# Weights of one of two expert lanes issued from GpSimd instead of SyncE

## The edit

GpSimd issues the loads of lane 1 in the rounds, with its own waits for the release of each half; SyncE issues those of lane 0. The first loads of lane 1 in a layer stay with SyncE and signal semaphores of their own, on which GpSimd waits before its first load. VectorE and ScalarE now share one counter that only marks passes.

```diff
+        z_early = {name: sem(f"back_{name}_early") for name in ("gate", "up", "down")}
-        ve_pass = sem("ve_pass")
-        sc_pass = sem("sc_pass")
+        ve_pass = sc_pass = sem("ve_sc_pass")
...
-                        e.dma_start(back[:, UNIT_ROOM[(name, n)], :, :], weights(name, n, bass.ds(l * NE + NE - 1, 1))).then_inc(z_full[s], 16)
+                        e.dma_start(back[:, UNIT_ROOM[(name, n)], :, :], weights(name, n, bass.ds(l * NE + NE - 1, 1))).then_inc(z_early[name], 16)
...
                 def part_of(name, k):
                     front = bass.ds(l * NE + entry(0, k, 0, NE - 1), 1)
-                    last = bass.ds(l * NE + entry(1, k, 0, NE - 1), 1)
                     new_front = entry(2, k, 0, 1)
-                    new_last = entry(3, k, 0, 1)
                     for n in range(2):
                         s = BLOCK_SLOT[(name, n)]
                         read = {"gate": (gate_read, gate_full), "up": (up_read, up_full), "down": dn_full}[name][n]
                         hold(read, base + k + 1)
                         e.dma_start(ring[:, s, :, :], weights(name, n, front), cond=new_front).then_inc(b_full[s], 16)
-                        e.dma_start(back[:, UNIT_ROOM[(name, n)], :, :], weights(name, n, last), cond=new_last).then_inc(z_full[s], 16)
...
+                def part_of(name, k):                      # GpSimd
+                    last = bass.ds(l * NE + pl.value_load(ctl[0:1, bass.ds(2 + MAXROUND + k, 1)], min_val=0, max_val=NE - 1), 1)
+                    new_last = pl.value_load(ctl[0:1, bass.ds(2 + 3 * MAXROUND + k, 1)], min_val=0, max_val=1)
+                    for n in range(2):
+                        s = BLOCK_SLOT[(name, n)]
+                        read = {"gate": (gate_read, gate_full), "up": (up_read, up_full), "down": dn_full}[name][n]
+                        pl.wait_ge(read, base + k + 1)
+                        pl.sem_inc(pool_pass, 1)
+                        src = {"gate": wg, "up": wu, "down": wd}[name][:, last, n, :, :].rearrange("p l c n -> p (l c) n")
+                        pl.dma_start(back[:, UNIT_ROOM[(name, n)], :, :], src, cond=new_last).then_inc(z_full[s], 16)
+
+                for name in ("gate", "up", "down"):
+                    pl.wait_ge(z_early[name], 32 * (l + 1))
+                    pl.sem_inc(pool_pass, 1)
+                    if name != "down":
+                        part_of(name, 0)
                 with pl.Fori(0, mid) as k:
                     pl.wait_ge(xe_turned, base + k + 1 + 1)
                     pl.sem_inc(pool_pass, 1)
                     rows_of(k + 1)
+                    part_of("gate", k + 1)
+                    part_of("down", k)
+                    part_of("up", k + 1)
+                part_of("down", mid)
...
-                    pe.wait_ge(z_full[s], 16 * (base + l + k + 2))
+                    pe.wait_ge(z_full[s], 16 * (base + k + 1))
```

More of the change, by code:

```diff
@@ L684, in _ @@
                         hold(b_full[BLOCK_SLOT[(name, n)]], 16 * (base + l + 1))
-                        hold(z_full[BLOCK_SLOT[(name, n)]], 16 * (base + l + 1))
                     if name != "down":
@@ L739, in _ @@
                 pl.dma_start(ygd[n * P:(n + 1) * P, :], zero).then_inc(y_zeroed, 16)
+            wg = a["w_exp_gate"].rearrange("l e (k c p) f -> p (l e) k c f", p=P, c=4)
+            wu = a["w_exp_up"].rearrange("l e (k c p) f -> p (l e) k c f", p=P, c=4)
+            wd = a["w_exp_down"].rearrange("l e (c p) (k n) -> p (l e) k c n", p=P, n=512)
             with pl.Fori(0, DEPTH) as l:
```

## What the kernel has to compute

```python
gates = jnp.sum(jax.nn.one_hot(sel_i, N_EXPERTS) * w[..., None], axis=1)   # top 2 of the best group
y = jnp.zeros_like(x)                                                       # x: (544, 1024)
for e in range(N_EXPERTS):                                                  # 16
    h = jax.nn.silu(x @ w_exp_gate[e]) * (x @ w_exp_up[e])                  # (1024, 512) each
    y = y + gates[:, e:e + 1] * (h @ w_exp_down[e])                         # (512, 1024)
```

## Where the time went without the edit

| | |
|---|---|
| median of three runs | 1642.64 us (1641.89 to 1647.93) |
| the profiled execution's own time | 1645.16 us |
| its span | 1643.3 us |
| TensorE matmul busy | 1448.0 us (88%) |
| VectorE busy | 583.0 us (35%) |
| ScalarE busy | 275.2 us (17%) |
| GpSimd busy | 90.4 us (5%) |
| SyncE's queue (q1) | 279.56 MB, 46.6% of 16 engines' span |
| GpSimd's queue (q0, software) | 25.69 MB, 4.2% |
| ScalarE's queue (q10) | 18.49 MB, 2.9% |

### One profiled run, no edit

The page is one execution under the profiler, slowest core; times in us unless marked ns, Lnnn a source line. Parts: engine busy times, 40 slices in busy tenths (PEclk is TensorE's granted clock), DMA queues, the critical chain, the costliest instruction groups (busy, mean ns, idle before and its releaser), DMA issues.

```text
span 1643.3 us, 21243 instructions
## 1 busy us (share of the span) xinstructions
PE 1448.0 (88%) x6922; PEld 746.0 (45%) x6922; DVE 583.0 (35%) x1173; ACT 275.2 (17%) x671; POOL 90.4 (5%) x128
## 2 busy tenths in 40 slices
PE   4999898897899999894989999979978999867688
PEld 1588446455343433331447864555543333322234
DVE  5057674334311111014520858643361111001056
ACT  2201244201201001000121012431021100000012
POOL 2000000000000000003000000010000000000110
PEclk9999999998999999996999999989989999999889
DMA  9412111343299989997031320014434899999921
GB/s 292 158 51 94 65 52 55 129 167 132 78 337 391 365 323 370 408 409 301 1 119 52 104 106 21 32 55 152 157 119 152 295 315 359 407 407 405 339 73 55
DMA packets 156874, 324.71 MB, mean 198 GB/s; under 512 B 11548, under 2 KB 14164, under 8 KB 156796
## 3 DMA queue, kind: packets, MB, share of 16 engines
q1 hardware_dynamic: 142410, 279.56, 46.6%
q0 software_dynamic: 7104, 25.69, 4.2%
q10 hardware_dynamic: 7282, 18.49, 2.9%
HBM read 427.52 MB, written 28.32 MB: 277 GB/s over the span
## 4 chain that ended last, share of the span: by engine, by line
issue 51%; PE 33%; SPq 6%; DMA 4%; POOL 3%; DVE 2%; ACT 1%; DVEq 0%; POOLq 0%; ACTq 0%
PE psum L1226 16%; PE psum L1253 8%; PE psum L1286 4%; SPq L680 3%; SPq L679 2%; POOL rr L724 2%; DMA region<-in_w_exp_up_dram 2%; PE psum L1207 1%; SPq L667 1%; PE psum L1168 1%; PE psum L1227 1%; DMA region<-in_w_exp_down_dram 1%; ACT xT L1506 1%; POOL region L776 1%; DMA xT<-mixed_rows,seat 1%
## 5 line engine op out<-in xcount | busy, mean ns | idle before, releaser
L1226 PE MATMUL psum<-ring,xT 128*64 128x512 f32 x800 | 359.9, 602 | 35.0 <-ACT xT L1506 15.2
L1227 PE MATMUL psum<-region,xT 128*64 128x512 f32 x800 | 360.6, 603 | 0.0
L1226 PEld LDWEIGHTS psum<-ring,xT 128*64 128x64 f32 x800 | 108.1, 139 | 249.9 <-issue 249.9
L1253 PE MATMUL psum<-ring,region 128*64 128x512 f32 x400 | 178.2, 597 | 13.4 <-DMA region<-in_w_exp_down_dram 6.4
L1254 PE MATMUL psum<-region 128*64 128x512 f32 x400 | 178.4, 597 | 0.0
L879 PE MATMUL psum<-xT,ring 128*128 128x272 f32 x768 | 176.5, 393 | 0.0
L879 PEld LDWEIGHTS psum<-xT,ring 128*128 128x128 f32 x768 | 145.8, 190 | 30.1
L938 PE MATMUL psum<-ring,xT 128*128 128x512 f32 (+1 forms) x288 | 135.9, 616 | 7.2 <-DVE region L1693 7.2
L2037 DVE COPY region<-psum 128x512 f32<-128x512 f32 x25 | 17.3, 692 | 351.2 <-PE psum L1254 351.2
L1286 PE MATMUL psum<-ring,xT 128*128 128x512 f32 x256 | 117.4, 617 | 1.5 <-issue 1.5
L1253 PEld LDWEIGHTS psum<-ring,region 128*64 128x64 f32 x400 | 54.4, 138 | 122.7 <-issue 122.7
(11 more groups left out here) (266 smaller groups left out, 1535.3 us busy)
## 6 DMA issues: line engine op xcount, KB each, us to landing
region<-in_w_exp_gate_dram SPq DMA_DIRECT2D x54, 1024.0 KB
ring<-in_w_exp_gate_dram SPq DMA_DIRECT2D x54, 1024.0 KB
region<-in_w_exp_up_dram SPq DMA_DIRECT2D x54, 1024.0 KB
ring<-in_w_exp_up_dram SPq DMA_DIRECT2D x54, 1024.0 KB
ring<-in_w_exp_down_dram SPq DMA_DIRECT2D x54, 1024.0 KB
region<-in_w_exp_down_dram SPq DMA_DIRECT2D x54, 1024.0 KB
ring<-in_w_in_dram SPq DMA_DIRECT2D x24, 1024.0 KB, 8.1
expert_results<-region ACTq DMA_DIRECT2D x25, 512.0 KB, 6.2
```

The costliest lines, as they stand in the source:

```text
L1226: pe.matmul(bank[b][front, :], xeT[:, kc, front], ring[:, BLOCK_SLOT[u], kc % 4, :], start=kc == 0, stop=kc == KC - 1)
L1227: m = pe.matmul(bank[b][last, :], xeT[:, kc, last], back[:, UNIT_ROOM[u], kc % 4, :], start=kc == 0, stop=kc == KC - 1)
L1253: pe.matmul(bank[5 + n][front, :], hT[:, q, front], ring[:, BLOCK_SLOT[u], q, :], start=q == 0, stop=q == 3)
```

## Measured

The edit cost 0.76% of the run time.

The changed kernel takes 1656.04 us (median of 7 runs, 1650.72 to 1661.26) against 1643.25 us for the kernel before (7 runs). The ratio is 1.0076, with a 95% interval of 1.0053 to 1.0099: slower by three quarters of a per cent. The profiled execution has a span of 1654.0 us against 1643.3 us, so 10.7 us have to be found.

The account below looks back on a forecast made before the run. The prediction took TensorE to pace the even rounds and a DMA saturated at 407 GB/s to bound the tails. Its terms, minus 0 to 5 and plus 0 to 8 us, led to 1645 us, range 1628 to 1670.

Parts of the forecast that it names:

- likeliest case: Whole kernel: time within 0.5% of the kernel before, chance 0.43; faster by over 0.5% had 0.24, slower 0.33.
- the prediction's own terms: Whole kernel: minus 0 to 5 us from the tails, plus 0 to 8 us of costs.
- The change removes no byte, so the tail keeps its length.: Expert rounds' tail: DMA flat at 407 GB/s, same bytes and release points; another issuer wins perhaps 0 to 5 us.
- SyncE's issue of 0.08 us: SyncE's queue: an issue taking 0.08 us when idle takes 2.2 us in the tail, a sign that transfers bound it.
- the 26 us it named: Second layer's tail: about 26 us lost against a full stage, with the first layer's 7 us all that order could win.
- The gather may come late by 1 us in some tail rounds, since it queues behind 2 MB of weights.: GpSimd's next-row gather: queues behind up to 2 MB, about 10 us at half rate, with a whole round to land.
- GpSimd needs 1 to 2 us for a load of 1 MB.: GpSimd's issuing of loads: 6 to 12 us of a 22.85 us round on an otherwise idle engine.
- The strongest way to a slower kernel: Software queue: lower rate or late descriptors stretch the saturated stretches by a tenth, giving about 1665 us.
- the 240 us named: Saturated DMA stretches of the kernel: some 240 us in all, which a slower software queue would stretch by a tenth.

## Looking back

### Why the forecast of the size was nearly right and its likeliest case wrong

The prediction was 1645 us, with 1628 to 1670 us as the range and "within half a per cent" as the likeliest case. The time was 1656.04 us, 0.76% slower, inside the range and outside the likeliest case. The range, 42 us wide, held by its width: the sum of the prediction's own terms ended at 8 us slower, the measured ratio comes to 12.5 us, and neither of the two ways to a slower kernel that it named, a slower software queue and a gather that is late by a microsecond in the tail, was the main cause.

**The main cause.** GpSimd's issuing of the back lane's loads, as a second queue beside SyncE's, is the cause of four fifths of the loss. With these loads put back on SyncE and all the rest of the change kept, the kernel took 1648.99 us, 0.15% above the kernel before (0.03 to 0.27%); the second queue is the other 0.6%. It shows in two places of the changed kernel's trace, and both went away with it. Two intervals in the tail of the first layer take 56.0 us in place of 51.9, and 52.0 with the loads back. And the first gather of the second layer, 0.5 MB, lands late, because 2 MB of weights that are needed later start 0.30 us after it and no longer 0.93 us after: TensorE waits 7.0 us for it instead of 3.6 us, and 3.7 us with the loads back.

How the queue costs this time is shown in part. The account that fits is one of order: transfers of different urgency that are issued from two engines share the DMA, and a later-needed one takes time from an earlier-needed one. For the gather it is shown, in kernels that differ in how far it is ahead of these weights: where they were held until the gather had landed, TensorE's wait fell to 4.2 us, and where the gather was issued 0.5 to 0.8 us behind them, it was 8.7 to 8.8 us. That GpSimd starts this gather later in the changed kernel has another reason, which is open: the DMA moves 1 GB/s in the 20 us before it. For the tail of the first layer it is argued: no kernel with two queues had its later-needed loads held back. All four kernels with two queues have 54.1 to 56.8 us in the two intervals, and all four with one have 51.2 to 52.8 us, but the last interval gives a part back. Over all three, two queues without the drain take 89.3 us, one hardware queue 87.5 to 87.9 us and one software queue in order 88.9 us.

**The clearest test of order, in a kernel beside the changed one.** With all loads of the rounds in GpSimd's one queue, SyncE's loads for the next stage ran ahead of their turn and stretched the last interval of the first layer's rounds from 36.0 to 49.1 us; the kernel took 1660.09 us. Two waits on SyncE, which only held later-needed transfers back, brought the interval to 37.6 us and the kernel to 1645.73 us, the time of the kernel before (ratio 0.9996, from 1.0080). No byte was saved by them and no load was made faster. On sharing, the Trainium skill, page "DMA: Bandwidth & Descriptors", section "Issuing engines are not separate DMA queues", says that DMAs started by different engines run on the same 16 DMA engines and interleave. The traces agree: in full windows of 20 us the changed kernel carries 400 to 415 GB/s and the kernel before 402 to 410.

**"The change removes no byte, so the tail keeps its length."** This is the step that failed. The premise held, and the full rate was the same; a queue is also an order, and the sum looked only at bytes. At equal bytes and rate, what lands first decides how long TensorE waits. The three tail intervals of the first layer went from 87.9 to 91.1 us. The last five of the second went from 154.5 to 156.5 us, but they took 156.5 us with the loads back on SyncE as well. The clock doesn't explain the first layer's part: the changed kernel ran at 1.2 GHz from 688 to 692 us, after a stretch in which TensorE had waited, but the granted clocks of the three tail intervals are 0.94, 1.00 and 0.95 before and 0.98, 0.89 and 1.00 after. The prediction also took SyncE's issue of 0.08 us for one on an idle queue; it stands at 669.75 us, where the DMA carried 400 to 410 GB/s. And the second layer's tail had more to win than the 26 us it named: its three slowest rounds took 30.7 us more than three rounds at TensorE's pace. Neither changes the sum.

**"The gather may come late by 1 us in some tail rounds, since it queues behind 2 MB of weights."** Wrong in mechanism. The gather was issued late, by up to 20.7 us, because the drain between the copy of the row numbers and the gather holds GpSimd until its own weight loads have landed; a semaphore wait for the landed loads gave the same gaps. TensorE waited for it 2.4 us in one tail round. But without the drain, with the gathers and loads of the rounds issued as soon as their buffers were free, the kernel took 1660.23 us, no less than with it; its rounds were 1.3 us shorter, and more than that was lost outside them. The most visible stall of the new trace was the cause of about 1 us of the loss in the rounds, and not of the rest.

**"GpSimd needs 1 to 2 us for a load of 1 MB."** Too high: 0.75 us, and 0.04 us for a skipped one. That GpSimd has room for it was right.

**The strongest way to a slower kernel: the software queue is slower or its descriptors late.** The side was right and the way was not. (A tenth of the 240 us named gives 1667 us rather than 1665.) The full stretches carry no less with it. In the kernel with one software queue in order, the three tail intervals of the first layer take 88.9 us against 87.9, and the last five of the second 154.4 us against 154.5.

**What was left out.** The change also touches waits that run in every round. With the loads back on SyncE an even round still takes 23.0 us instead of 22.9, and the kernel 2.5 us more (0.15% of the 0.76%), a fifth of the loss. The even rounds give 1.1 us of it. TensorE now waits for two different counts. That its extra register work is the cause was only argued from the diff. The kernel with one software queue counts both lanes alike and has even rounds of 22.6 to 22.8 us, which fits and also helps its total by an estimated 3.5 us; without that help it would stand 0.2% above the kernel before, near the kernel with the loads back. So its verdict rests on its intervals more than on its total.

**Still open.** The shares of the two places in the total are not separable at this noise: with the first gather put ahead of the early loads the wait fell to 4.2 us, and the ratio only from 1.0076 to 1.0062, within both intervals. Why GpSimd's first gather of the second layer starts 1.9 us after its copy before and 2.6 us after in the changed kernel was not tried; it is 1.9 us again with the loads back on SyncE, and 3.3 to 3.6 us in the kernels where VectorE copies the later row numbers. Nor was a kernel with two queues and the later-needed loads held back. The second layer's rounds take 311.8 us against 309.6 in the changed kernel, but 312.9 with the loads back on SyncE, so that part is not the second queue's. The kernel without the drain also lost 4.6 us between the layers, where its clock was 0.88 for 100 us against 0.95 before; what set that off is not known. It keeps its total from being a clean measure of what the drain is worth.

### What to carry to other kernels

When the DMA is full, splitting one queue in two added no rate here and gave up the order: the bytes that are needed next can then share with bytes that are needed later. Before moving transfers to another engine's queue, list what else that engine and the old one will issue in the full stretches, the small urgent gather and the loads of the next stage above all, and hold the later-needed ones back with a wait. And test the most visible new stall by taking it away before calling it the cause: here a stall of 20 us cost the rounds about 1 us.

### What was not expected of the hardware

- A drain on GpSimd behaves as if it waited until the DMAs that GpSimd itself issued have landed: 0.9 us with none in flight, 10.5 us behind two loads of 1 MB, 20.7 us on a full DMA. A semaphore wait for the same loads gave 9 and 18 us.
- GpSimd issues a load of 1 MB in 0.75 us and goes on; six of them went out in 7 us on a full DMA, where one issue on SyncE's queue took 2.2 us in the kernel before.
- Both kinds of queue filled the DMA alike: 402 to 410 GB/s in the full windows with the hardware queues alone, 410 and 412 GB/s from 700 to 740 us with all expert loads of the rounds in the software queue.
